# Splitting the last tile's normalised rows around the routing steps, and moving its residual ahead of the tile before

**Profile.** The page is one execution under the profiler, slowest core; times in us unless marked ns, Lnnn a source line. Parts: engine busy times, 40 slices in busy tenths (PEclk is TensorE's granted clock), DMA queues, the critical chain, the costliest instruction groups (busy, mean ns, idle before and its releaser), DMA issues.

```text
span 1711.7 us, 20220 instructions
## 1 busy us (share of the span) xinstructions
PE 1624.6 (95%) x7870; PEld 1350.8 (79%) x7870; DVE 1522.1 (89%) x1212; ACT 1037.9 (61%) x865; POOL 440.8 (26%) x225
## 2 busy tenths in 40 slices
PE   3999999998999999999999989899999999999992
PEld 3787777887788888888888869788888888888881
DVE  5898977467899999999999988899999999999997
ACT  7521113225777777777777634587777777777762
POOL 2122222223235332222322100014523232222310
PEclk9899999998999999999999999899999999999996
DMA  9799643306999999999999875399999999999986
GB/s 353 229 351 350 238 153 114 153 37 238 408 351 384 383 385 387 387 384 379 384 391 389 324 290 224 118 341 375 386 380 390 383 387 387 379 387 388 382 314 259
DMA packets 130906, 552.89 MB, mean 323 GB/s; under 512 B 28357, under 2 KB 47329, under 8 KB 81657
## 3 DMA queue, kind: packets, MB, share of 16 engines
q1 hardware_dynamic: 97514, 503.30, 77.2%
q0 software_dynamic: 18432, 33.60, 5.2%
q10 hardware_dynamic: 14864, 14.69, 2.5%
HBM read 534.69 MB, written 50.37 MB: 342 GB/s over the span
## 4 chain that ended last, share of the span: by engine, by line
PE 89%; DVE 6%; ACT 3%; DMA 2%; issue 1%; POOL 0%; SPq 0%; DVEq 0%; ACTq 0%
PE ps L1983 13%; PE ps L1986 13%; PE ps L1990 13%; PE ps L2000 7%; PE ps L2003 7%; PE ps L2007 6%; PE ps L1825 3%; PE ps L1826 3%; PE ps L1827 3%; PE ps L1777 3%; PE ps L2033 2%; PE ps L1955 2%; PE ps L1957 1%; PE ps L2133 1%; PE ps L1956 1%; PE ps L1858 1%
## 5 line engine op out<-in xcount | busy, mean ns | idle before, releaser
L1582 DVE TENSOR_TENSOR unit_low<-unit,unit_high 128x2048 fp32r<-128x2048 f32 x384 | 856.8, 2288 | 5.1 <-ACT unit_high L1060 5.1
L1060 ACT ACTIVATE unit_high<-unit 128x2048 fp32r<-128x2048 f32 x384 | 735.5, 1915 | 60.6 <-DMA unit<-in_moe_w_up_dram 21.5
L838 POOL DMA_INDIRECT expert_rows<-y_out,assignment x64 | 224.8, 3513 | 780.4 <-DVE y_out L1611 757.3
L1983 PE MATMUL ps<-unit_high,block_columns_high 128*128 128x512 f32 x1024 | 280.6, 396 | 4.5 <-ACT block_columns_high L982 4.5
L1990 PE MATMUL ps<-unit_high,block_columns_low 128*128 128x512 f32 x1024 | 274.4, 390 | 0.7 <-DVE block_columns_low L1587 0.7
L1986 PE MATMUL ps<-unit_low,block_columns_high 128*128 128x512 f32 x1024 | 274.5, 390 | 0.1
L1986 PEld LDWEIGHTS ps<-unit_low,block_columns_high 128*128 128x128 f32 x1024 | 192.2, 188 | 41.6 <-DVE unit_low L1582 0.5
L1990 PEld LDWEIGHTS ps<-unit_high,block_columns_low 128*128 128x128 f32 x1024 | 192.1, 188 | 41.4 <-DVE block_columns_low L1587 1.2
L1983 PEld LDWEIGHTS ps<-unit_high,block_columns_high 128*128 128x128 f32 x1024 | 188.1, 189 | 40.9 <-ACT block_columns_high L982 5.4
L2000 PE MATMUL ps<-unit_high,act_columns_high 128*128 128x512 f32 x512 | 143.3, 402 | 1.8 <-ACT act_columns_high L1079 1.8
L1079 ACT ACTIVATE act_columns_high<-ps 128x512 fp32r<-128x512 f32 x64 | 38.3, 599 | 172.3 <-PE ps L2033 172.3
(11 more groups left out here) (247 smaller groups left out, 1959.9 us busy)
## 6 DMA issues: line engine op xcount, KB each, us to landing
unit<-in_moe_w_gate_dram SPq DMA_DIRECT2D x128, 1024.0 KB, 7.8
unit<-in_moe_w_up_dram SPq DMA_DIRECT2D x128, 1024.0 KB, 7.4
unit<-in_moe_w_down_dram SPq DMA_DIRECT2D x128, 1024.0 KB, 8.4
cond_w<-in_w_ada_dram SPq DMA_DIRECT2D x80, 512.0 KB, 5.9
y_in<-expert_rows SPq DMA_DIRECT2D x16, 1024.0 KB, 7.1
x_rows<-in_x_dram SPq DMA_DIRECT2D x8, 1024.0 KB, 9.8
cond_w<-in_w_ada_dram SPq DMA_DIRECT2D x8, 1024.0 KB, 11.0
in_w<-in_w_in_even_dram ACTq DMA_DIRECT2D x12, 512.0 KB, 9.5
```

The lines of the kernel that those rows point to most:

```text
L838: g.indirect_dma_start(out=y_dram[l], out_offset=bass.IndirectOffsetOnAxis(ap=index, axis=0), in_=src[:, :], in_offset=None, bounds_check= ...
L1060: a.activation(high[k][:, :], raw[i % SLOTS][:, :], ACT.Copy).then_inc(unit_high, 1)
L1582: v.tensor_tensor(low[i % SLOTS][:, :], raw[i % SLOTS][:, :], high[k][:, :].bitcast(F32), ALU.subtract)\
L1983: mm(dst, xT_hi[:, q, :], high[k][:, cols], start=q == 0, stop=False)
```

**Old kernel.**

| | before |
|---|---|
| time, median of 3 runs | 1716.66 us (1715.85 to 1716.78) |
| span of the profiled execution | 1711.7 us (its own time is not listed apart from the three runs) |
| PE busy | 1624.6 us (95%) |
| DVE (VectorE) busy | 1522.1 us (89%) |
| ACT (ScalarE) busy | 1037.9 us (61%) |
| POOL (GpSimd) busy | 440.8 us (26%) |
| chain that ended last | PE 89%, DVE 6%, ACT 3%, DMA 2% |

**Task.**

```python
x = x + g_m * pool_mixer(rmsnorm(x, norm_mix_g) * (1 + sc_m) + sh_m)
h = rmsnorm(x, norm_ffn_g) * (1 + sc_f) + sh_f       # rows that the experts read
g_logits = h @ w_gr + b_gr                           # 4 groups
e_logits = h @ w_er + b_er                           # 32 experts, 8 in a group
# top-1 group, then top-2 experts in it; gates from two softmaxes
# assignments sorted by expert, each expert runs a block of 128 rows:
y = (silu(xblk @ w_gate[e]) * (xblk @ w_up[e])) @ w_down[e]
x = x + g_f * sum_of_gated(y)
```

**Modification.** The residual of tile 7 moves ahead of tile 6's rows on VectorE. Tile 7's `entry_rows` is split into its three instructions: the reciprocal stays ahead of the second choice of experts, the product with the scale stands behind the choice and the numbers, and the addition of the shift, with the signal `xn_ready` that the store waits for, stands behind `place_rows(1, 1)`. On ScalarE the squares and columns of tile 7 (`last_entry`) come ahead of the store of tile 6.

```diff
--- before.py
+++ after.py
@@ -1150,8 +1150,8 @@
                     entry_columns(1, k - 2)
                 if 0 <= k - 3:
                     store_rows(k - 3)
+            last_entry(1)
             store_rows(NT - 2)
-            last_entry(1)
             store_rows(NT - 1)
             moe(1)
 
@@ -1733,15 +1733,19 @@
                     pool_residual(k - 2)
             pick_experts(1, 0)
             numbers(1, 0)
-            entry_rows(1, NT - 2)
             for half in range(2):
                 pool_residual(NT - 1, half)
+            entry_rows(1, NT - 2)
             place_rows(1, 0)
             count_before(1, 0)
-            entry_rows(1, NT - 1)
+            ch.link(row_root(1, NT - 1))
             pick_experts(1, 1)
             numbers(1, 1)
+            last_row = xn[(NT - 1) % 2][:, :]
+            ch.link(v.scalar_tensor_tensor(out=last_row, in0=xr[:, NT - 1, :], scalar=rstd[:, N_FFN1, NT - 1:NT],
+                                           in1=a_ffn[1][:, :], op0=ALU.mult, op1=ALU.mult))
             place_rows(1, 1)
+            v.tensor_tensor(last_row, last_row, b_ffn[1][:, :], ALU.add).then_inc(xn_ready, 1)
             keep_table(1, 0)
             moe(1)
             dve.wait_ge(final_loaded, 16)
```

**After the run.** The edit hardly moved the run time (+0.43%).

| | before | after |
|---|---|---|
| time, median of 5 runs | 1716.66 us (1715.85 to 1718.07) | 1724.56 us (1724.10 to 1725.93) |
| ratio after / before | | 1.0043, 95% interval 1.0032 to 1.0053 |
| span of the profiled execution | 1711.7 us | 1722.5 us (its own time 1724.56 us) |
| PE / DVE / ACT busy | 1624.6 / 1522.1 / 1037.9 us | 1629.4 / 1522.1 / 1037.6 us |

The change made the kernel 7.9 us slower. The two spans differ by more, 10.8 us, because they drifted apart before the change acts: TensorE's last pooled product, behind which all the rest of the stage hangs, began at 1075.05 us before and at 1077.34 us after. So times of the stage are counted from the start of that product, here called the mark.

A forecast was written before the change was run, and what follows sets the result against it. Bound by VectorE's chain of choice, places and table, with ScalarE's queue beside it; ScalarE's delay less slack, 8.3 - 0.9 - 0.7 = 6.7 us, reaches the end: 1723.5 us, range 1720.5 to 1727.0.

The forecast's parts named there:

- VectorE gains little: VectorE between last pooled tile and layer 1's first expert: places end perhaps 0.4 us sooner, the table no sooner.
- ScalarE is the loss: ScalarE's queue before the first expert: weight parts wait for tile 7's rows, 8.5 us later; exponentials' table load moves 8.3 us.
- Slack of 1.6 us, so a slip of 6.7 us at the first expert: Around the columns' low part: slack of 0.9 us before it and 0.7 after leaves 6.7 of 8.3 us.
- the slip reaches the end: Experts after the first: TensorE runs them without a gap, so the 6.7 us slip carries through to the kernel's end.
- A lower granted clock after the longer pause may add something: TensorE at layer 1's first expert: a lower clock after its longer pause may add time; no size given.
- The rival way: ScalarE's weight parts aren't held by the store, only VectorE's earlier choice counts: about 1715.5 us; no separate chance given.

**Why the prediction was right.**

The kernel got 7.9 us slower (1716.66 to 1724.56 us, ratio 1.0043, interval 1.0032 to 1.0053). The main cause: splitting the last tile's normalised rows finishes them 8.4 us later, and ScalarE's queue, which issues their store, stands still until then, with the high parts of the first expert's weights waiting behind the store although all that they need is there. So the first expert's product with the low part of the gathered columns began 6.7 us late, and from there to the expert's silu it took 1.9 us more, at a lower clock. The prediction said 1723.5 us and named this cause. Here "late" and "sooner" compare two traces, in times counted from the start of TensorE's last pooled product; the silu is the first result read from the first expert's gate product.

**VectorE gains little: right.** The prediction had the choice of experts begin sooner, but a wait for TensorE's pooled product come in, and 1.28 us come back between choice and places, so that the places end about 0.4 us sooner and the table no sooner. The trace after the change has the choice 1.6 us sooner, the wait at 0.78 us, the end of the places 0.47 us sooner, and the token numbers 0.12 us later. The new order alone, without the split, took 1717.22 us against 1716.78: no difference that can be seen.

**ScalarE is the loss: right.** It was to start its weight parts 8.5 us late and started 8.4 us late, and the table load behind them moved by 8.4 us (8.3 predicted, 0.2 less than its own 8.5 with no reason given). The proof is by both ends. Holding ScalarE back in the kernel before, with VectorE's order, rows and store untouched, cost 9.0 us; the gather came 1.2 us late there too, but its transposes were done 1.75 us before ScalarE came to them. Letting SyncE issue the store in the changed kernel, so that ScalarE ran free, gave 3 of the 7.9 us back (1721.61 us). The Trainium skill's page "TensorE: Matmul & The Clock Gate" (section "Architectural detail: the array is 16× 32×32, not 1× 128×128") calls the queues of ScalarE and VectorE strictly first in, first out; by that the trace agrees, with 12.96 us in which ScalarE idled ahead of work that, with the store elsewhere, ran 13 us sooner.

**Slack of 1.6 us, so a slip of 6.7 us at the first expert: right.** The prediction took 0.9 us off the 8.3 for an idle time of VectorE ahead of the columns' low part, and 0.7 for the time between its end and the first product that reads it. The low part began 7.44 us late and the product 6.74. That the slip reaches the end was right too: from the first expert's silu to the end of the span it took 603.6 us before and 603.5 after.

**"A lower granted clock after the longer pause may add something": named, but left without a size.** This is the term that was missing from the sum of 6.7 us. TensorE paused for 2.2 us ahead of the first transposes and 2.3 us behind them; at about 1106.8 us, in the second pause, the granted clock fell from 1.00 to 0.50, that is from 2.4 to 1.2 GHz, and it was 0.50 until about 1117 us. From the start of the product that reads the columns' low part to the first silu it took 5.73 us against 3.84: 1.9 us. With products that nobody reads in these pauses and in those between the first products the granted clock stayed at 1.00 and the same stretch took 4.00 us; the time fell to 1723.77 us, too small a step to be told from the change's own time. 6.7 and 1.9 are the 8.6 us by which the silu was late in the trace, beside 7.9 us by the times.

**Not in the prediction: a second wait right behind the first.** The gather of the expert's rows waits for the same store. It began 2.3 us late in the changed kernel, where the weight parts hid it, since the transposes were done at 1104.84 us and ScalarE came to them only at 1106.10. Once SyncE issued the store, the gather ended last, and with it came a longer pause of TensorE, 3.25 us, and the lower clock: that is why freeing ScalarE gave back only 3 of 7.9 us, where about 6.5 had been expected of it. With TensorE kept busy as well, the kernel took 1718.35 us against 1718.05 before. So the two waits don't add: ScalarE held back cost 9.0 us, the late gather with ScalarE free 4.8, most of which is the clock, and both together 7.9; the first expert starts with the later of the two.

The rival way, in which ScalarE isn't held and VectorE's sooner choice counts (1715.5 us), did not come: even with ScalarE free the kernel was not faster than before (1721.61 us, and with TensorE kept busy 1718.35 against 1718.05).

What stays open: by the trace the kernel with ScalarE free and TensorE kept busy is 2.6 us late at the first silu, by the times 0.3 us (-1.2 to 2.2); the scatter of executions ahead of this stage, some us, is too wide to settle which.

**What to carry to other kernels.**

When an instruction is moved later, look up everyone who waits for its signal, and above all what stands behind that waiter in the same queue: here a store's issue, of 0.33 us, held 8 us of ready work. Issue such a store from a queue that has nothing urgent behind it, or (not tried here) put it behind that work, before splitting what it waits for. Even so ask what the split is to gain: here the store from another queue, with TensorE kept busy, only brought the kernel back to the time before, since the places ended 0.5 us sooner and the table no sooner. And price a longer pause of TensorE twice: once as the pause, and once as the products after it at the lower clock.

**What the runs showed of the hardware that was not expected.**

GpSimd's issue of the first expert's gather took 1.04 us in the five traces in which none of VectorE's low parts (two inputs from SBUF, 2.29 us each) ran meanwhile, and 2.12 and 2.09 us in the two with the store on SyncE, in which one did. The gather that follows took 1.86 and 1.87 us there, and 3.13 us in the kernel without the split. Each of these five long issues ended 0.88 to 0.91 us behind the end of the low part that was running when it began, although in three of them the next low part had begun by then; in the kernel before, the second gather's issue began 0.55 us ahead of a low part and took 1.01 us. So in these traces an issue that met a running low part lasted until 0.9 us behind its end, and one that began first was not stretched; no run moved the low parts alone to test it. Freeing ScalarE let VectorE start its low parts earlier, and by this reading that is what slowed the gather. The Trainium skill's page "GPSIMD Engine Reference" (section "1. Specifications") says that GpSimd shares its SBUF interfaces with VectorE and contends with its instructions that have two SBUF inputs; by that the traces agree, with 1.04 against 2.09 to 3.13 us.

In the changed kernel what stood right ahead of the fall of the granted clock, at about 1106.8 us, were a pause of TensorE of 2.2 us, 1.2 us of transposes, and 2.0 us of a second pause of 2.3. With the store on SyncE it fell at about 1103.8 us, 2.0 us into a pause of 3.25. In the kernel before, one pause of 1.1 us behind the transposes left it at 1.00. In all three it had risen from 0.50 only at 1100.0 to 1100.5 us, and in the changed kernel it was back at 1.00 from about 1117 us on.
